# Two kinds of attention heads computed between the product tiles of a projection, not after it

## The diff under test

The stages of the stick-breaking and of the dilated heads are taken out. Their work is cut into steps, and each step is set behind one product tile `p` of the 96: `sb_step(h)` = 8 + 4h is where head h begins, `dil_step(u, i)` = 48 + 2(3u + i). Norms of q and k are set at tiles 0 to 5 and 40 to 45. Products keep banks 0 to 3; q/k transposes, scores, the second matrix and outputs take one bank each, 4 to 7 (before: two each, taken in turn). TensorE does the step of tile p right after the products of p; ScalarE and VectorE do it after the split of tile p + 4. The loop of three rounds is written out on TensorE, ScalarE and VectorE. The 16 columns of `a_gla` (`side`) go ahead of the loop. The running sums of `ada_rows` move from `xres` to space in `bhi`, `ada_columns` writes bank 4. Constants are fetched at other points.

```diff
 # TensorE
-            drive(pe, 3, 48, proj1_tile, {47: proj1_ada}, single=True)
-            side(16, 1)
-            stage_end(pe, "pe")
...
+            def sb_pe(p):
+                for h in range(SB_HEADS):
+                    at = p - sb_step(h)
...
+                    if at == 0:
+                        pe.wait_ge(S("qk_scaled"), 1)
+                        if h >= 1:
+                            pe.wait_ge(S("sb_qkt"), 2 * h)
+                        for i, col in enumerate((qcol, kcol)):
+                            for b in range(TB):
+                                ins = nc.tensor.transpose(bank[4][:, i * 256 + b * P:i * 256 + (b + 1) * P],
+                                                          src[:, b, col:col + DH], ident[:])
+                        ins.then_inc(S("sb_T"), 1)
+                    elif at == 2:
+                        pe.wait_ge(S("sb_qkt"), 2 * (h + 1))
+                        if h >= 1:
+                            pe.wait_ge(S("sb_sp"), h)
+                        mm(Z[:, 0:256], k[:, 0:P], q[:, 0:256], start=True, stop=True)
+                        mm(Z[:, 256:384], k[:, P:256], q[:, P:256], start=True, stop=True).then_inc(S("sb_z"), 1)
+                    elif at == 5:
+                        pe.wait_ge(S("sb_spm"), h + 1)
+                        if h >= 1:
+                            pe.wait_ge(S("sb_e"), h)
+                        mm(C[:, 0:P], negtri, sp_[:, 0:P], start=True, stop=True)
...
+                    elif at == 7:
+                        pe.wait_ge(S("sb_w"), h + 1)
+                        evacuated(group_of(v + DH - 1))
+                        if h >= 1:
+                            pe.wait_ge(S("sb_out"), h)
+                        mm(O[:, 0:P], proj1[:, 0, v:v + DH], W[:, 0:P], start=True, stop=True)
...
+            side_products(16, 1)
+            for it in range(3):
+                for k, (is_product, j) in enumerate(BRANCH_ORDER):
+                    if not is_product:
+                        continue
+                    p, q = 32 * it + j, 4 * it + j // 8
+                    if j % 8 == 0:
+                        group_free(n_proj1 + q)
+                    products(t_proj1 + 48 * it + k, 0, [(ahi, alo, 2 * (j % 8)), (ahi, alo, 2 * (j % 8) + 1)],
+                             (2 * (q % 2), 2 * (q % 2) + 1), j % 8 == 0, j % 8 == 7, j)
+                    if p == 1:
+                        side_flip(16, 1)
+                    sb_pe(p)
+                    dil_pe(p)
+                    if j == 31:
...
+                        ada_columns(t_proj1 + 48 * (it + 1), it + 4, acc1, 4)
+            stage_end(pe, "pe")
...
-            H = SB_HEADS
-            pe.wait_ge(S("qk_scaled"), 1)
-            for i in range(H + 3):
-                if i < H:
-                    qk_transposes("sb", i, i)
...
-            stage_end(pe, "pe")
...
-            attention("dil")
-            stage_end(pe, "pe")
 # ScalarE
+            def sb_act(p):
...
+                    if at == 2:
+                        act.wait_ge(S("sb_z"), h + 1)
...
+                        A(ZS, Z, ACT.Copy).then_inc(S("sb_zs"), 1)
+                        chain.step(A(L, Z, ACT.Abs))
+                        chain.step(A(L, L, ACT.Exp, scale=-1.0))
+                        A(L, L, ACT.Ln, bias=1.0).then_inc(S("sb_ln"), 1)
+                    elif at == 6:
+                        act.wait_ge(S("sb_e"), h + 1)
+                        act.wait_ge(S("sb_em"), h + 1)
+                        A(ZS, ZS, ACT.Exp).then_inc(S("sb_w"), 1)
+                    elif at == 7:
+                        act.wait_ge(S("sb_o"), h + 1)
+                        A(bhi[:, h, :], bank[7][:, 0:256], ACT.Copy).then_inc(S("sb_ohi"), 1)
...
+            for p in range(96 + 4):
+                if p < 96:
+                    proj1_split(p)
+                else:
+                    branch_split(p - 96, 0, 0)
+                if p in (1, 3):
+                    lead_evac((p + 1) // 2)
+                if p >= 4:
+                    proj1_slot(p - 4)
 # VectorE
+            def qk_norm_dve(p, first, no, col, gain):
+                at = p - first
+                if at in (1, 2):
+                    b = at - 1
+                    dve.wait_ge(S("qk_sq"), 2 * no + b + 1)
+                    V.reduce_sum(stat[:, 16 + 12 * b:28 + 12 * b], SQ1[:, b].rearrange("p (h n) -> p h n", n=DH), AX.X)\
+                        .then_inc(S("qk_sqsum"), 1)
...
+                if at in (4, 5):
+                    b = at - 4
...
+                    step(V.tensor_tensor(v, v, stat[:, 16 + 12 * b:28 + 12 * b].rearrange("p (h a) -> p h a", a=1)
+                                         .to_broadcast([P, 12, DH]), ALU.mult))
...
+            def sb_dve(p):
...
+                    if at == 0:
+                        head_transposed("sb", h, qkt_sb, V_SBQ, V_SBK)
+                    elif at == 3:
+                        dve.wait_ge(S("sb_ln"), h + 1)
+                        V.scalar_tensor_tensor(L, bank[5][:, 0:384], 0.0, L, ALU.max, ALU.add).then_inc(S("sb_sp"), 1)
...
+                    elif at == 5:
+                        dve.wait_ge(S("sb_c"), h + 1)
...
+                    elif at == 7:
+                        out_lo("sb", h, h, bank[7][:, 0:256])
...
+            for p in range(96 + 4):
+                if p < 96:
+                    split_item(t_proj1 + 48 * (p // 32) + item(p % 32), 0, u_proj1 + p, 0)
+                else:
+                    branch_split(p - 96, 0, 0)
+                if p in (1, 3):
+                    lead_evac((p + 1) // 2)
+                if p >= 4:
+                    proj1_slot(p - 4)
+                if p < 96:
+                    for k in range(item(p % 32) + 1, 48):
+                        if BRANCH_ORDER[k][0]:
+                            break
+                        ada_rows(t_proj1 + 48 * (p // 32) + k, 0, BRANCH_ORDER[k][1], acc1)
             stage_end(dve, "dve")
```

More of the change, by code:

```diff
@@ L289, in program, with sb_step, dil_step, group_of @@
         moe_pe, moe_act, moe_dve = S("moe_pe"), S("moe_act"), S("moe_dve")
+        SB_NORM, DIL_NORM, DIL_FIRST = 0, 40, 48
+        def sb_step(h):
+            return 8 + 4 * h
+        def dil_step(u, i=0):
+            return DIL_FIRST + 2 * (3 * u + i)
+        def group_of(col):
+            return col // COLS
         block = ctx.enter_context(nc.Block())
@@ L682, in normed, with side_products @@
                 pe.wait_ge(S("norm_lo"), 8 * NORMS[key]["no"] + chunks // 2)
-            def side(n, no, bias=None):
+            def side_products(n, no, bias=None):
                 pe.wait_ge(S("side_lo"), no)
@@ L700, in side @@
                 ins.then_inc(S("side_done"), 1)
+            def side(n, no, bias=None):
+                side_products(n, no, bias)
+                side_flip(n, no)
             def qk_transposes(kind, h, n):
@@ new lines, in dil_pe @@
+            def dil_pe(p):
+                a = ATT["dil"]
+                for n in range(DIL_SLOTS * DIL_GROUPS):
+                    u, i = divmod(n, DIL_GROUPS)
+                    at, past = p - dil_step(u, i), p - dil_step(u) - i
+                    src, qcol, kcol, v = att_cols("dil", a["head"](u, i))
+                    Z, T, O = bank[5], a["pt"][:, n % 2], bank[7]
+                    if at == 0:
+                        if n == 0:
+                            pe.wait_ge(S("qk_scaled"), 2)
+                            pe.wait_ge(S("mod_done"), 7)
+                        if n >= 1:
+                            pe.wait_ge(S("att_qkt"), 2 * n)
+                        for c, col in enumerate((qcol, kcol)):
+                            for b in range(TB):
+                                ins = nc.tensor.transpose(bank[4][:, c * 256 + b * P:c * 256 + (b + 1) * P],
+                                                          src[:, b, col:col + DH], ident[:])
+                        ins.then_inc(S("att_T"), 1)
+                    elif at == 2:
+                        pe.wait_ge(S("att_qkt"), 2 * (n + 1))
+                        if n >= 1:
+                            pe.wait_ge(S("att_log"), n)
+                        q, k = a["qkt"][:, n % 2, 0], a["qkt"][:, n % 2, 1]
+                        mm(Z[:, 0:P], q[:, 0:P], k[:, 0:P], start=True, stop=True)
+                        mm(Z[:, P:384], q[:, P:256], k[:, 0:256], start=True, stop=True).then_inc(S("att_S"), 1)
+                    if past == 12:
+                        pe.wait_ge(S("att_pt"), n + 1)
+                        evacuated(group_of(v + DH - 1))
+                        if i == 0 and u >= 1:
+                            pe.wait_ge(S("att_out"), u)
+                        mm(O[:, 0:P], src[:, 0, v:v + DH], T[:, 0:P], start=(i == 0), stop=False, skip_group_check=True)
+                        mm(O[:, P:256], src[:, 0, v:v + DH], T[:, P:256], start=False, stop=False, skip_group_check=True)
+                        mm(O[:, P:256], src[:, 1, v:v + DH], T[:, 256:384], start=False, stop=(i == DIL_GROUPS - 1),
```

(231 more changed lines are left out.)

161 lines of the change are left out of this document (30 added, 131 removed).

## The computation

```python
mod = silu(c) @ w_ada + b_ada                     # six rows of shifts, scales and gates
h = rms_norm(x, gain) * (1 + scale1) + shift1
proj = h @ w_in                                   # 2048 wide in, split into the columns below
q_sb, k_sb, v_sb, q_dil, k_dil, v_dil, q_gla, k_gla, v_gla, r_gla, a_gla, gate_cols = split(proj)
o_sb  = stick_breaking_attention(rms_norm(q_sb), rms_norm(k_sb), v_sb)            # 6 heads of 128
o_dil = dilated_mixture(rms_norm(q_dil), rms_norm(k_dil), v_dil, alibi_slopes)    # 2 slots x 3 groups
o_gla = rms_norm(gla_chunked(q_gla, k_gla, v_gla, log_sigmoid(a_gla ...))) * silu(r_gla)
y = g0 * (o_sb @ w_br_sb) + g1 * (o_dil @ w_br_dil) + g2 * (o_gla @ w_br_gla)
x = x + gate1 * (y @ w_out)

def stick_breaking_attention(q, k, v):            # per block of 128 queries
    z = q @ k.T * scale
    log_rest = where(causal, log_sigmoid(-z), 0)
    after = reverse_cumsum(log_rest) - log_rest
    return where(causal, exp(log_sigmoid(z) + after), 0) @ v
```

## Where the time went without the edit

| What | Value |
|---|---|
| Time, median of 3 | 3216.33 us (3214.28 to 3217.31) |
| The profiled execution: its time, its span | 3211.53 us, 3209.8 us |
| TensorE busy | 2909.0 us, 91% of the span, 12771 matmuls |
| VectorE, ScalarE busy | 1979.2 us (62%), 1480.1 us (46%) |
| Mean granted TensorE clock of the span | 0.933 of full |
| DMA | 676.76 MB, mean 211 GB/s |
| Chain that ended last | TensorE 75%, of it the three product lines L641, L642, L643 23% each |

### Profiler output for the unedited kernel

One profiled execution on the slowest core, in us unless ns is written; L12 is line 12 of the kernel. 1 busy time (PEld: TensorE's weight loads), 2 busy tenths in 40 slices (PEclk: granted clock), 3 DMA queues, 4 the chain that ended last, 5 costly groups with the idle time before them and its releaser, 6 DMA issues.

```text
span 3209.8 us, 38239 instructions
## 1 busy us (share of the span) xinstructions
PE 2909.0 (91%) x12771; PEld 2358.5 (73%) x12771; DVE 1979.2 (62%) x2206; ACT 1480.1 (46%) x1757; POOL 13.0 (0%) x21
## 2 busy tenths in 40 slices
PE   3799955799999899999999989977779999999989
PEld 3688853378887678888888868855668887878767
DVE  7876653367777744554555554446664557989875
ACT  3344343244444444444434444434354436777763
POOL 0000000000000000000000000000000000000000
PEclk8899976599999999999999999976889999999999
DMA  9988830078887746665665657710425568999964
GB/s 339 339 284 283 283 102 19 2 244 277 288 283 268 237 151 189 191 193 186 190 196 182 197 142 194 193 51 14 135 83 189 185 197 303 371 351 356 365 243 142
DMA packets 347283, 676.76 MB, mean 211 GB/s; under 512 B 23800, under 2 KB 114320, under 8 KB 346656
## 3 DMA queue, kind: packets, MB, share of 16 engines
q1 hardware_dynamic: 345664, 669.29, 63.2%
q0 software_dynamic: 1504, 5.95, 0.6%
HBM read 673.04 MB, written 2.10 MB: 210 GB/s over the span
## 4 chain that ended last, share of the span: by engine, by line
PE 75%; DVE 5%; ACT 3%; issue 1%; DMA 1%; DVEq 0%; ACTq 0%; POOL 0%; SPq 0%; POOLq 0%
PE bank L641 23%; PE bank L643 23%; PE bank L642 23%; PE bank L845 1%; PE bank L918 1%; ACT big L1222 0%; PE bank L848 0%; PE bank L1091 0%; DVE alo L1709 0%; PE bank L922 0%; DVE big L2212 0%; ACT whi L1206 0%; PE bank L920 0%; DVE big L2177 0%; DVE wlo L1683 0%
## 5 line engine op out<-in xcount | busy, mean ns | idle before, releaser
L641 PE MATMUL bank<-whi,ahi 128*128 128x512 f32 x2400 | 944.6, 394 | 43.2 <-DVE wlo L1873 30.2
L1671 DVE TENSOR_TENSOR wlo<-raw,whi 128x1024 fp32r<-128x1024 f32 x540 | 653.7, 1224 | 483.3 <-ACT whi L1200 478.7
L642 PE MATMUL bank<-wlo,ahi 128*128 128x512 f32 x2400 | 939.7, 392 | 0.0
L643 PE MATMUL bank<-whi,alo 128*128 128x512 f32 x2400 | 939.6, 392 | 0.0
L1200 ACT ACTIVATE whi<-raw 128x1024 fp32r<-128x1024 f32 x540 | 567.5, 1059 | 580.1 <-PE bank L643 524.9
L641 PEld LDWEIGHTS bank<-whi,ahi 128*128 128x128 f32 x2400 | 454.4, 189 | 139.1 <-issue 29.5
L643 PEld LDWEIGHTS bank<-whi,alo 128*128 128x128 f32 x2400 | 453.9, 189 | 96.1
L642 PEld LDWEIGHTS bank<-wlo,ahi 128*128 128x128 f32 x2400 | 454.5, 189 | 93.5
L1193 ACT ACTIVATE whi<-raw 128x1024 fp32r<-128x1024 f32 x280 | 296.7, 1061 | 432.2 <-PE bank L643 372.3
L1873 DVE TENSOR_TENSOR wlo<-raw,whi 128x1024 fp32r<-128x1024 f32 x280 | 341.8, 1224 | 205.9 <-ACT whi L1193 203.2
L641 PE MATMUL bank<-whi,bhi 128*128 128x512 f32 x944 | 369.8, 392 | 32.6 <-DVE wlo L1671 32.6
(11 more groups left out here) (441 smaller groups left out, 1892.6 us busy)
## 6 DMA issues: line engine op xcount, KB each, us to landing
raw<-in_w_in SPq DMA_DIRECT2D x296, 512.0 KB, 4.6
raw<-in_w_ada SPq DMA_DIRECT2D x192, 512.0 KB, 5.3
raw<-in_w_ffn_in SPq DMA_DIRECT2D x352, 256.0 KB, 3.3
raw<-in_w_expert_gate SPq DMA_DIRECT2D x128, 512.0 KB, 5.6
raw<-in_w_expert_up SPq DMA_DIRECT2D x128, 512.0 KB, 6.5
raw<-in_w_expert_down SPq DMA_DIRECT2D x128, 512.0 KB, 6.2
raw<-in_w_ffn_out SPq DMA_DIRECT2D x88, 512.0 KB, 4.3
raw<-in_w_out SPq DMA_DIRECT2D x64, 512.0 KB, 4.6
```

What stands on the lines that cost most here:

```text
L641: mm(o, shi[:, kc, T], whi[:, s, c], start=st, stop=False)
L642: mm(o, shi[:, kc, T], wlo[:, s, c], start=False, stop=False)
L643: ins = mm(o, slo[:, kc, T], whi[:, s, c], start=False, stop=en)
L1671: V.tensor_tensor(wlo[:, t % 4], raw[:, t % 8], whi[:, t % 4].bitcast(F32), ALU.subtract)\
```

## Forecast, written ahead of the run

The prediction took TensorE to bound the projection's loop. Head stages off, TensorE's share and waiting back: 117 - 33 - 12 = 72 us less than 3216, so 3144 us, 8 times in 10 between 3122 and 3172.

## Measured

The edit saved 2.4% of the run time.

| | Before | After |
|---|---|---|
| Time, median (lowest to highest) of 4 runs each on the same chip | 3215.62 us (3214.28 to 3217.31) | 3137.53 us (3136.70 to 3140.52) |
| Ratio, 95% interval | 1 | 0.9759 (0.9742 to 0.9775) |
| Span of the profiled execution | 3209.8 us | 3134.9 us |
| Mean granted TensorE clock of the span | 0.933 | 0.945 |

The page of the kernel after, part 5, has these lines in the place of the earlier trace rows; ScalarE's splits still wait for TensorE.

The account below looks back on a forecast made before the run.

Parts of the forecast that it names:

- What leaves the path: Between projection loop and linear attention: the two head stages, about 431 to 548 us, leave the path whole, 117 us.
- the constants' fetch stays: Before the linear attention: the fetch of constants stays where it was, at the stage's end.
- What comes back in the loop: Projection loop: TensorE's share of the head stages returns at the loop's clock, 53 x 0.63 = 33 us.
- That TensorE bounds the loop: Projection loop, 230 to 330 us: TensorE always busy at full clock; VectorE has 30 and ScalarE 60 us to spare.
- The step that was off: waiting: Projection loop with the heads in it: waiting at the two norms and at late head steps, together 12 us.
- 4 us at each norm: Loop tiles with norms: VectorE's reductions and multiplications use up three tiles of lead; 4 us of waiting at each of two.
- 4 us at late steps: Projection loop: 4 us more for steps of the heads that come late from ScalarE.
- The way to the other side: Projection loop: in-order waits for head steps lower TensorE's clock, 184 us more, end 3336 us; called unlikely, slower given 0.04.
- 69 such tiles: Projection loop: 69 tiles carry steps and would run at the lower clock, at twice 2.66 us a tile.
- two tiles of room for each step: Projection loop: each step has two tiles, over 5 us, until TensorE asks for its result, making the clock loss unlikely.
- the prediction had 72 us: Whole kernel: predicted gain, 117 - 33 - 12 = 72 us less.

## Review

### Why the prediction was right

**The main cause.** The heads' work is a row of short steps in which TensorE waits for ScalarE and VectorE. Done in stages of their own, before the change, these steps held the core for about 111 us (5.0 us of them a fetch of masks, `big<-in_consts`, on the chain that ended last); done between the product tiles they cost 34.7 us, because the products fill the waiting. With everything else of the change kept and only the heads moved behind the last product tile, the kernel took 8.1 us more than the kernel before beside it (3222.1 against 3214.0 us); with the heads between the tiles it took 78.1 us less (3137.5 against 3215.6 us). The rival explanation, that the written-out loop, the side columns' new place, the earlier fetches or the two stage ends less bring the gain, needed 3190 us or less there and falls. What the stage ends gave stays open within 11 us: by so much the heads alone were slower in that kernel than in the kernel before, and a smaller gain could hide behind it.

**What leaves the path.** The prediction took 117 us off, the time from the end of the projection to the linear attention's first work, and said that the constants' fetch stays. But its 117 us hold such a fetch too (TensorE idled 4.8 us for it before), and after the change TensorE still idles 6.1 us for the drain at the stage's end and the fetch, so the heads' stages gave back about 111 us. This term was 6 us too large.

**What comes back in the loop.** The prediction carried TensorE's 53 us, run at a mean clock of 0.63, into the loop at full clock as 33 us. Measured against the kernel with the heads behind the loop, their work there is 32.3 us at a granted clock of 1.00. How much of this close fit is luck stays open: the same work repeated right behind itself cost 26.1 us, so some 6 us of the 32.3 are a price of changing between products and steps, for which the prediction had no term. Moving the work also moved it from a mostly slower to the faster level of the clock: behind the loop the same instructions kept TensorE busy 61 us at a mean of 0.53, in a stretch of 128 us in which it idled more than half of the time. The Trainium skill, page "TensorE: Matmul & The Clock Gate", section "Part 1: The HAM clock gate", gives 1.2 GHz for an idle array and 2.4 GHz for a busy one; these windows agree, 0.53 with TensorE idle half of the time and 1.00 in the loop.

**That TensorE bounds the loop.** With each transpose and matmul of the heads done twice, the time rose by 25.7 us and TensorE was busy 328.7 of 329 us. The rival that splits or loads set the pace allowed at most 12 us. The repetition costs 26.1 us of work, 6.2 us less than the first pass; that the changes between products and steps are paid once explains 3.4 us of this as far as the trace shows (0.09 us at each of 38 places), and the rest was not separated.

**The step that was off: waiting.** The prediction estimated 4 us at each norm and 4 us at late steps, 12 us. TensorE waited 2.4 us in all, at five steps, none over 0.6 us, and none at the first head behind a norm. At the norms the backlog of VectorE was real but smaller than the lead of four tiles. With 41.5 us of extra work on VectorE it broke through, as waits of 3.1 and 2.8 us behind the two norms, and the time rose by 14.2 us. So the mechanism existed and the size was wrong; the loop is nearer to this limit than its idle TensorE time shows.

**The way to the other side.** The prediction's rival was that the steps' waits bring the clock to its lower level in all tiles with steps, 184 us. It counted 69 such tiles; TensorE has steps behind 38, and in the whole loop after the change its granted clock was 1.00. In a small size the rival is real: with the extra work on VectorE the traced execution lost 6.8 us to stretches at 0.50, with the steps closer together 3.4 us.

**Why the waits are so few.** The spacing of the steps does it. In the timeline of the kernel after the change, ScalarE and VectorE take from 197.55 to 205.40 us for the way from the first head's scores to the masked sums, with weight splits in between that are left out here (start, length, what, idle before):

```profile
197.55 0.47 ACT L1420 ACTIVATE xres<-bank 128x384 f32<-128x384 f32 x1
197.92 0.48 ACT L1421 ACTIVATE xres<-bank 128x384 f32<-128x384 f32 x1
198.42 1.28 ACT L1422 ACT_TABLE_LOAD   x1
199.72 0.53 ACT L1422 ACTIVATE xres<-xres 128x384 f32<-128x384 f32 x1
200.26 1.28 ACT L1423 ACT_TABLE_LOAD   x1
201.55 0.53 ACT L1423 ACTIVATE xres<-xres 128x384 f32<-128x384 f32 x1
...
204.20 0.55 DVE L2024 SCALAR_TENSOR_TENSOR xres<-bank,xres 128x384 f32<-128x384 f32 x1
...
205.11 0.29 DVE L2027 TENSOR_TENSOR xres<-xres 128x128 f32<-128x128 f32 x1
```

That is 7.9 us, and three product tiles of 2.7 us between the scores and the sums are 8.2 us; the sums began at 205.67 us, 0.3 us after the mask was done. At the other five heads the way took 6.9 to 7.6 us, and at two of them TensorE waited 0.5 us. With one tile between the steps, TensorE waited 20.5 us, 12.5 of them at exactly this place, and the kernel lost 25.9 of its 78 us. The way itself was shorter then, 5.8 us at the first head and 4.5 us at the next, since no splits stood in it; two tiles of room, 5.4 us, were not tried. The prediction named two tiles of room for each step as the reason why waits were unlikely; that held, though its sum still charged 12 us for them.

**The sum.** With the measured terms, 111 off, 32.3 and 2.4 back, the gain is 76 us, and the traces differ by 75.9 us over this stretch; the prediction had 72 us. That it came within 7 us of the measured time is partly luck: two terms were off by 6 and 10 us, against each other.

### What to carry to other kernels

A stage made of short steps that pass from engine to engine is cheap to hide in a loop that TensorE bounds: only TensorE's own part of it, at the loop's clock, returns in the time (here 34.7 of about 111 us). Give each step as many product tiles of room as its way through the other engines takes with the loop's own work in between (here 6.9 to 7.9 us, three tiles; one was too few, two were not tried), and check the load of the engine that makes the products' operands where the new work crowds, not its mean. Before counting a stage as removed, look for the transfer or drain at its end that the next stage will wait for in its place.

### What the runs showed of the hardware that was not expected

- A change of ScalarE's function table cost 1.28 us and nothing else that shows: the pass before it ended at 198.40 us and the next began at 199.72. The Trainium skill, page "ScalarE: Activation LUTs", section "What ACT_TABLE_LOAD costs", gives about 2.66 us for a switch, a drain included; here the measurement decides, 1.3 us, with a pass that had already been waited for.
- In the loop a small matmul step between products of 512 columns has a price of its own of about 0.16 us beside its work, an estimate from two runs (6.2 us at 38 places), of which 0.09 us is seen as a later second product (0.32 us after the first, against 0.23).
- Single short waits were followed by stretches at the lower level of the clock. With the steps closer together (20.5 us of waits, none over 3.1 us) the granted clock stood at 0.50 from 223 to 226 us, after a wait of 1.9 us, and from 295 to 298 us, after one of 1.8 us; but waits of 1.9 us at 240, 258 and 276 us and one of 3.1 us at 204 us were not followed by one. With the extra work on VectorE (12.5 us of waits) it happened three times, after waits of 3.1 and 2.8 us and among several of up to 1.1 us. With 2.4 us of waits, none over 0.6 us, the clock was 1.00 in the whole loop. When a wait brings the clock down, these runs do not show.
